# Moving the LayerNorm steps of the output stage to other product slots

## The diff under test

For blocks 2 to 8 the channel sums and their low part move from slots 2 and 4 of the block before to slots 11 and 13 of the block before that. The other steps move: mean from 6 to 1, centre from 6 to 2, squares from 7 to 3, their sums from 7 to 4, columns from 9 to 5, spread from 10 to 7, normalise from 10 to 9, silus from 11 to 10, gate from 12 to 11. Block 1 has a table of its own. The loads of conv_b and of silu_zb are issued one slot earlier, GpSimd takes the sums after the forms and the column power of a slot, and ScalarE's half of an out form step is placed ahead of the copy of P7.

```diff
-        LN_SLOT = {"sums": 2, "sum_low": 4, "mean": 6, "centre": 6, "squares": 7, "square_sums": 7, "columns": 9,
-                   "spread": 10, "normalise": 10, "silus": 11, "gate": 12}
+        def ln_slot(L, step):
+
+            if L == 1:
+                return {"sums": 1, "sum_low": 3, "mean": 4, "centre": 4, "squares": 5, "square_sums": 6, "columns": 7,
+                        "spread": 8, "normalise": 9, "silus": 10, "gate": 11}[step]
+            return {"mean": 1, "centre": 2, "squares": 3, "square_sums": 4, "columns": 5, "spread": 7,
+                    "normalise": 9, "silus": 10, "gate": 11}.get(step)
...
         def sums_now(m, i, step):
 
-            return m // 2 + 1 if ln_now(m, i, step) else None
+            if m < 2 and ln_slot(1, step) == 7 * m + i:
+                return 1
+            if m // 2 + 2 <= OBLOCKS and 7 * (m % 2) + i == {"sums": 11, "sum_low": 13}[step]:
+                return m // 2 + 2
+            return None
...
-                    if t == 11 and L + 2 <= OBLOCKS:
+                    if t == 10 and L + 2 <= OBLOCKS:
                         load_cb(L + 2)
-                    if t == 13 and L + 2 <= OBLOCKS:
+                    if t == 12 and L + 2 <= OBLOCKS:
                         load_zb(L + 2)
...
-                    if sums_now(m, i, "sums") is not None:
-                        sums(sums_now(m, i, "sums"))
-                    if sums_now(m, i, "sum_low") is not None:
-                        sum_low(sums_now(m, i, "sum_low"))
                     if m + 1 < PAIRS:
...
                     if ln_now(m, i, "columns"):
                         column_rstd(m // 2 + 1)
+                    if sums_now(m, i, "sums") is not None:
+                        sums(sums_now(m, i, "sums"))
+                    if sums_now(m, i, "sum_low") is not None:
+                        sum_low(sums_now(m, i, "sum_low"))
...
+                if form_step(n):
+                    out_form_high(*form_step(n))
                 wait_c_free(act, n)
                 copy(n, P7, QC, copied_c)
                 if ends and w < 4:
                     form_high(w, P6)
-                if form_step(n):
-                    out_form_high(*form_step(n))
```

More of the change, by code:

```diff
@@ L675, in h_part_of @@
             return hrow[m % 2][:, row, DA * half:DA * (half + 1)]
-        LN_SLOT = {"sums": 2, "sum_low": 4, "mean": 6, "centre": 6, "squares": 7, "square_sums": 7, "columns": 9,
-                   "spread": 10, "normalise": 10, "silus": 11, "gate": 12}
+        def ln_slot(L, step):
[4 more added lines that the diff above has]
+                    "normalise": 9, "silus": 10, "gate": 11}.get(step)
         def ln_now(m, i, step):
             L = m // 2 + 1
-            return L <= OBLOCKS and LN_SLOT[step] == 7 * (m % 2) + i
+            return L <= OBLOCKS and ln_slot(L, step) == 7 * (m % 2) + i
         def sums_now(m, i, step):
-            return m // 2 + 1 if ln_now(m, i, step) else None
+            if m < 2 and ln_slot(1, step) == 7 * m + i:
[3 more added lines that the diff above has]
+            return None
         block = ctx.enter_context(nc.Block())
```

## The program it belongs to

```python
hn = rms_norm(x, norm_g)
h_a, b_a, c_a, z_a, a_b, g_b, z_b = jnp.split(hn @ w_in, SPLITS, axis=-1)   # 7 sections of 512
out_a = b_a * causal_dwconv(hist_a, c_a * h_a, conv_a_w) * silu(z_a)        # 3 taps
conv_b = causal_dwconv(hist_b, a_b * sigmoid(g_b), conv_b_w)                # 31 taps
s_b = silu(layer_norm(conv_b + conv_b_bias, ln_b_g, ln_b_b))                # over 512 channels
out_b = s_b * silu(z_b)
y = rms_norm(x + jnp.concatenate([out_a, out_b], -1) @ w_out, final_norm_g)
```

## The kernel as it stood

| what | value |
|---|---|
| median of 3 runs | 1576.06 us (1563.42, 1576.89, 1576.06) |
| profiled execution | 1563.42 us, its span 1561.6 us, granted TensorE clock 0.994 |
| TensorE busy, 260 to 1000 us (input projection) | 738.52 of 740 us |
| TensorE busy, 1262 to 1309 us (output stage) | 42.24 of 47 us, granted clock 1.00 |
| TensorE busy, 1309 to 1356 us (output stage) | 43.64 of 47 us, granted clock 0.96 |
| the same 47 us: VectorE, GpSimd, ScalarE busy | 34.64, 34.54, 18.75 us |
| load of a conv_b block (1 MB), issue to landing | 6.8 to 7.0 us |

### One profiled run, no edit

One profiled execution on the slowest core, in us unless ns is written; L12 is line 12 of the kernel. 1 busy time (PEld: TensorE's weight loads), 2 busy tenths in 40 slices (PEclk: granted clock), 3 DMA queues, 4 the chain that ended last, 5 costly groups with the idle time before them and its releaser, 6 DMA issues.

```text
span 1561.6 us, 19762 instructions
## 1 busy us (share of the span) xinstructions
PE 1521.5 (97%) x7184; PEld 1335.4 (86%) x7184; DVE 1285.8 (82%) x1231; ACT 588.9 (38%) x973; POOL 765.2 (49%) x675
## 2 busy tenths in 40 slices
PE   9999999999999999999999999999999998999997
PEld 8999999888888888888888888888897777777775
DVE  7699999988977997877998879788996767767775
ACT  5453433433331533333353322234443334434433
POOL 2877878012525321442332230146547667788763
PEclk9999999999999999999999999999999999999999
DMA  7898786899998899999889877758786544534431
GB/s 255 326 352 341 286 288 248 296 314 307 330 311 257 261 296 348 320 310 291 254 278 314 276 231 242 226 178 266 219 242 235 183 153 154 179 142 143 175 122 68
DMA packets 119824, 391.10 MB, mean 250 GB/s; under 512 B 17956, under 2 KB 23076, under 8 KB 116144
## 3 DMA queue, kind: packets, MB, share of 16 engines
q1 hardware_dynamic: 119728, 389.84, 73.6%
HBM read 281.31 MB, written 108.48 MB: 250 GB/s over the span
## 4 chain that ended last, share of the span: by engine, by line
PE 82%; POOL 7%; DVE 5%; issue 4%; ACT 1%; DMA 1%; POOLq 0%; DVEq 0%; ACTq 0%
PE ps L2180 27%; PE ps L2182 27%; PE ps L2181 26%; POOL w_ring L1276 3%; POOL out_in_form L1276 1%; POOL rstd L1080 1%; DMA w_ring<-weight_forms 1%; POOL row_mean_sq_eps L1075 1%; DVE h_rows_even L2113 1%; PE ps L2314 1%; DVE conv_b L2000 1%; PE ps L2307 1%; DVE w_ring_f L2012 1%; DVE w_ring_f L2015 1%; DVE w_ring_f L2000 0%
## 5 line engine op out<-in xcount | busy, mean ns | idle before, releaser
L1960 DVE SCALAR_TENSOR_TENSOR ps<-v,conv_b_taps,ps 128x920 f32<-128x920 f32 (+2 forms) x580 | 630.8, 1088 | 17.8
L2180 PE MATMUL ps<-xf,w_ring 128*128 128x460 f32 (+1 forms) x1624 | 603.1, 371 | 1.5 <-issue 0.8
L2182 PE MATMUL ps<-xf,w_ring 128*128 128x460 f32 (+1 forms) x1624 | 602.7, 371 | 0.0
L2181 PE MATMUL ps<-xf,w_ring 128*128 128x460 f32 (+1 forms) x1624 | 600.9, 370 | 0.0
L2180 PEld LDWEIGHTS ps<-xf,w_ring 128*128 128x128 f32 x1624 | 305.5, 188 | 36.0 <-issue 3.1
L2181 PEld LDWEIGHTS ps<-xf,w_ring 128*128 128x128 f32 x1624 | 305.5, 188 | 33.9
L2182 PEld LDWEIGHTS ps<-xf,w_ring 128*128 128x128 f32 x1624 | 305.0, 188 | 34.1
L1472 ACT ACTIVATE sets<-ps 128x460 f32<-128x460 f32 x168 | 92.8, 552 | 468.5 <-PE ps L2182 468.5
L1267 POOL TENSOR_TENSOR w_ring<-w_ring_f,w_ring 128x512 fp32r<-128x512 f32 x28 | 39.6, 1415 | 231.6 <-ACT w_ring L1502 231.6
L1218 POOL TENSOR_TENSOR sets<-sets 128x460 f32<-128x460 f32 x42 | 54.2, 1291 | 139.6 <-ACT sets L1472 139.6
L1276 POOL TENSOR_TENSOR w_ring<-w_ring_f,w_ring 128x512 fp32r<-128x512 f32 x59 | 90.3, 1542 | 59.0 <-DVE w_ring_f L2015 54.7
(11 more groups left out here) (222 smaller groups left out, 2168.1 us busy)
## 6 DMA issues: line engine op xcount, KB each, us to landing
w_ring<-weight_forms SPq DMA_DIRECT2D x294, 512.0 KB, 5.5
x_raw<-in_xT SPq DMA_DIRECT2D x32, 460.0 KB, 6.5
weight_forms<-xf SPq DMA_DIRECT2D x7, 2048.0 KB, 13.3
weight_forms<-w_ring SPq DMA_DIRECT2D x7, 2048.0 KB, 12.6
out_weight_forms<-w_ring SPq DMA_DIRECT2D x28, 512.0 KB, 6.7
w_ring_f<-in_w_in SPq DMA_DIRECT2D x56, 256.0 KB, 3.7
xf_f<-in_w_in SPq DMA_DIRECT2D x26, 512.0 KB, 6.1
x_row<-in_x_prompt SPq DMA_DIRECT2D x24, 512.0 KB
```

What stands on the lines that cost most here:

```text
L1960: dve.scalar_tensor_tensor(dst, window, wb[:, j, k:k + 1], part, ALU.mult, ALU.add).then_inc(taps_done, 1)
L2180: pe.matmul(out, ahi, bhi, start=(start and x == 0), stop=False, skip_group_check=goes_on)
L2181: pe.matmul(out, ahi, blo, start=False, stop=False, skip_group_check=goes_on)
L2182: mm = pe.matmul(out, alo, bhi, start=False, stop=(stop and x == len(terms) - 1), skip_group_check=goes_on)
```

## On the chip

The kernel now needs 1.4% more time.

The changed kernel takes 1593.48 us (median of four runs, 1590.30 to 1596.43) beside 1573.17 us before (1563.42 to 1576.89): a ratio of 1.0142, 95% interval 1.0112 to 1.0173, which is some 22 us. The two profiled executions lie further apart, 1592.6 and 1561.6 us of span, since the one of before is the fastest of its runs.

What follows compares the result with a forecast made beforehand. TensorE was taken to bound the kernel. Shorter LayerNorm waits and P7's cost gave -10 - 7 + 4 = -13 us, slow clock -3: some -16 us, so 1560 us, range 1544 to 1578.

Steps and rivals of the forecast that it cites:

- the channel sums move into a hole in GpSimd's queue: Output stage, GpSimd: the moved channel sums were to fall into idle time; no cost was put on this.
- The mean's wait of 5.7 us, to go away: Output stage, TensorE: the 5.7 us wait at the mean vanishes, since sums now have two slots or more of lead.
- Half of the 7 us of slow clock, to come back: Output stage, TensorE: slices with the longest wait show 1.4 us more busy time, 7 over five blocks; about half saved, -3.
- The columns' wait, 15.3 us to some 8, and the spread's 4.5 us to nothing: Output stage, TensorE: columns' wait shrinks, keeping 1.2 us per block, 8 of 15.3 us; the spread's 4.5 us vanishes.
- Half a microsecond more per block for P7, behind centre on VectorE: Output stage: centre, 2.19 us, precedes P6's addition, for which P7 waits; 0.5 us more per block, 4 us in all.
- The row scalings were to come 1.5 us earlier: Output stage: earlier gates should bring row scalings forward by 1.5 us, limiting P7's added wait to 0.5 us per block.
- ScalarE's step counted as zero: Input projection: moving ScalarE's out form step can only cost, TensorE being busy 738.52 of 740 us; counted as zero.
- The strongest other way: Row scalings no earlier, P7 waits 2.2 us more in seven blocks, conv_b load delays sums and forms: 1590 us; slower 0.11.

## Review

### Why the prediction was wrong

The prediction was 1560 us, some 16 us faster, in a range up to 1578; the change made the kernel some 22 us slower.

**The main cause.** GpSimd's channel sums were moved to slot 11, 4.5 us of work per block ahead of the forms P5, P6 and P2, the sums' low part and two row powers in GpSimd's queue, and beside VectorE's form sums, which they slow. TensorE then waited for the low part at the mean, 33.5 us in all for 5.7 before. With these sums cut to 8 of 512 columns and all else as changed, the kernel took 1571.77 us in place of 1593.48, and the loss was gone. The 21.7 us are what this work costs in its new place; what it cost in the old place was not measured.

**The step that failed: "the channel sums move into a hole in GpSimd's queue", at no cost.** The hole was there, 10.13 us long before the change. But the same change moved the silus ahead of the high part of P1 on ScalarE. GpSimd idled 6.84 us for that part, made P1's low part where the hole had been, in 2.95 us for 1.26 before, and began the sums at its end, at 1335.15 us, 1.1 us after the gate, when VectorE's form sums ran as well. The load of conv_b was not what it waited for: issued at 1326.94, it landed 5.8 us later, at about 1332.8. This order is read from the traces; no run put the silus back. A hole has to be looked at with the change made, on all the queues that feed it.

**The mean's wait of 5.7 us, to go away.** It rose to 33.5 us. I gave it "two slots or more of lead" by counting slots on GpSimd from sums to mean, and not what stands between them in its queue: three forms' low parts, 4.6 us. Even with the sums cut short the mean waited 15.6 us.

**Half of the 7 us of slow clock, to come back.** The opposite: after a wait of 4.89 us matmuls ran at 0.42 us for about 5 us, and TensorE's busy time grew by 8.8 us between the two profiles. Part of the 8.8 is scatter, since the profile before is of its fastest run: with ScalarE's step alone moved the kernel was as fast as before, and TensorE was busy for 1526.1 us, midway between 1521.5 and 1530.3. The 7 us were misread as well. They came from two stretches of 47 us with 43.64 and 42.24 us of busy time, read as one "with that wait" and one without; both hold a wait of 1.83 us at the columns, ending at 1300.92 and at 1347.31, and only behind the second did matmuls start 0.43 us apart. The clock did not fall at each such wait, so they give no price for the wait.

**The columns' wait, 15.3 us to some 8, and the spread's 4.5 us to nothing.** 9.2 us and nothing were measured; both were sound.

**Half a microsecond more per block for P7, behind centre on VectorE.** In the changed kernel P7's wait fell to 1.1 us, since TensorE was already late at the mean. When the mean was taken from the high part alone, and so no longer waited, P7 waited 33.6 us for the addition of P6 behind centre, and only 9.8 us came back. The row scalings were to come 1.5 us earlier; from gate to second row power it took 4.9 us longer.

**ScalarE's step counted as zero.** Moved alone in the kernel before, it gave a ratio of 1.0001 (0.9982 to 1.0019). It does add waits, 9.8 us in the changed kernel where 3.7 were left with the step put back, but they did not show in the time.

**The strongest other way** named 1590 us, by P7's full 2.2 us and by sums that hold up GpSimd's forms. Its time was near, in part by luck: P7's wait did not grow in the changed kernel. The other half was close to the mechanism, the sums holding up GpSimd's forms, but they did so by their own work and late start and not by the load, and TensorE paid at the mean, which this way did not name. I gave it 0.11.

What stays open: how much of the 21.7 us is GpSimd's time in the queue and how much VectorE's form sums, slowed by 2.0 and 0.9 us per block. Cutting the sums took away both, and no run separates them. The trace of the changed kernel speaks for the queue on the way to the mean: GpSimd had no gap from 1332.23 to 1345.52, and ScalarE's high part of P6, which needs the slowed form sum, was done at 1339.21, before GpSimd came to these forms at 1339.67.

### What to carry to other kernels

When a step is moved into an engine's idle time, look at which queue ends that idle time and what the move does to it: here the silus, moved by the same change, brought P1's low part into the hole first. Count the lead of a result in what stands ahead of it in its engine's queue, not in slots of the schedule. And when one wait is taken away and the time hardly moves, look for the next wait that the same late engine feeds: 33.5 us at the mean became 33.6 us at P7.

### What the runs showed of the hardware

VectorE and GpSimd slowed each other when both added pairs of tiles in SBUF. A 128x512 sum of VectorE took 2.71 us beside GpSimd's 128x1024 sum and 0.69 us without it; it began at 1335.84 and ended at 1338.55, about half a microsecond after GpSimd's operation, which ran from 1335.15 to 1338.00. The Trainium skill, "SBUF — State Buffer", Who interferes with whom, states that a VectorE instruction with two SBUF inputs contends with a GpSimd instruction that reads SBUF, and that the order of issue decides which of the two blocks; the trace agrees here, 2.71 us for 0.69.

It went the other way too. VectorE's gate, which began first, ran from 1331.74 to 1334.03 in its usual 2.29 us; GpSimd's low part of P1, begun at 1332.23 beside it, took 2.95 us for 1.26 and ended 1.15 us after the gate. GpSimd's 128x1024 sum, 2.85 us for 2.39 in its old place, began 0.6 us before the end of a form sum of VectorE.

So a long time of a small GpSimd operation need not be its own. The sums cut to 128x16 and 128x8 took 0.67 and 0.70 us, but each began inside a form sum of VectorE (1325.10 to 1326.29 and 1326.39 to 1327.08) and ended less than 0.1 us after it. In the changed kernel an operation of 128x1 on GpSimd took 0.19 us alone, and another of that size 1.17 us beside VectorE's scaling of rows, ending at 1349.00 where the scaling ended at 1348.94.
